# Decoder block on eight cores: the normalised tokens are transposed by crossbar DMA instead of TensorE

## The chip, the cores and the metric

The kernel runs on all 8 cores of one Trainium2 chip. Each core takes half of one of four sequences, 1024 tokens, and works alone: no core waits for another. The metric is the device time of the slowest core in microseconds (us), the median of several runs. The engines of a core are called PE (TensorE), DVE (VectorE), ACT (ScalarE), POOL (GpSimd) and SP (SyncE, which here only issues DMAs).

## The reference

One decoder block over hidden states of 2048 features. Four RMS norms feed matrix products; the fifth, the final one, gives the output.

```
u = rmsnorm(h, g_mix);  proj = u @ w_in           # q, k, v, z, xBC, dt and two gates
h = h + (sigmoid(g_a) * (attention @ w_attn_br) + sigmoid(g_s) * (ssd @ w_ssd_br)) @ w_o
f = rmsnorm(h, g_ffn);  h = h + (silu(f @ w_gate) * (f @ w_up)) @ w_down
h = h + sigmoid(rmsnorm(h, g_ple) @ w_ple_gate) * (p @ w_ple_proj)
return rmsnorm(h, g_final)
# rmsnorm(x, g) = x * rsqrt(mean(x*x) + eps) * g, over the 2048 features of a token
```

## The kernel before

All tiles lie in one SBUF buffer (`arena`), all PSUM tiles in eight banks (`pb`), so the profile's names are `arena` and `pb` almost everywhere, and most instructions carry line 114, that of the helper `P.I`. DMAs carry line 129 and are all issued by SP, in program order. There is no scheduler: every engine runs its instructions in the order in which the Python code emits them. The helper keeps for each tile its last writer and its readers, and puts the waits for them ahead of an instruction; `P.barrier()` makes every engine wait for everything that was issued before it.

The program is a chain of stages with a barrier between most of them. A core first runs a prefix over the half sequence before its own (norm, key and value of the last 128 tokens, convolution and state scan), then the main part over its own half: norm, q/k/v, attention, convolution and scan, gating, merge, `w_o`, norm, feed-forward, norm, per-layer gate, final norm. Weights come in 2 MB pieces (`acquire`, lines 334 to 369): SP loads piece i+2 and ACT casts piece i+1 while piece i is used, so that the weights of a stage are on their way before the stage begins.

Matrix products want the normalised tokens with the features on the partitions. Four stages make this transposed copy, `UT`, 16 blocks of 128 features by 1024 tokens in bf16, in eight tiles of 128 tokens:

- **n1** and **n2** are the two calls of `norm_from_dram` (lines 425 to 444), over the prefix (`xprev`) and over the core's own tokens (`x`). SP loads each tile of 1 MB into one of two buffers, `xs`.
- **n3** and **n4** are the two calls of `norm_from_H` (lines 1060 to 1073), ahead of the feed-forward and of the per-layer gate. The tokens are in SBUF already (`H`).

A tile goes through `norm_stage1` (lines 396 to 402): DVE clears an accumulator, ACT squares the tile and sums, ACT takes the root, DVE the reciprocal, and ACT writes the scaled tile in bf16 into one of two buffers, `ub`. Then `norm_stage2` (lines 404 to 414): PE transposes the 16 blocks of 128x128 into two PSUM banks, and DVE multiplies each bank by the norm's weight (a number per partition by now) and writes it into `UT`. The code emits stage 1 of tile t+1 ahead of stage 2 of tile t. No matrix product runs beside it: each of the four stages ends with a barrier.

The **final norm** (lines 1161 to 1179) has no transposition. Its loop is: clear, square, root, reciprocal, and then one DVE instruction that multiplies the tile by the reciprocal and by `gfb`, the weight copied to all partitions by a DMA of 1 MB; SP stores the result.

Of the kernel before, what the change touches and what calls it, by code (L numbers as in the profile page):

```python
# [7 lines left out]
F32 = mybir.dt.float32  # L8
# [30 lines left out]
class Prog:  # L39
# [201 lines left out]
def _cst_layout():  # L241
    names = [("ident", 128), ("tri", 128), ("ustr", 128), ("ones", 128), ("rotm", 128), ("amask", 256),
             ("amask0", 256), ("invf", 1), ("flag", 1), ("gmix", 16), ("gffn", 16), ("gple", 16), ("gssd", 16),
# [16 lines left out]
def build(NT, plan=None, stop_after=None):  # L260
# [14 lines left out]
    gfin_d = din("g_final", [D])  # L275
    WD = {k: din(k, list(v)) for k, v in WSPEC.items()}
# [7 lines left out]
    with st:  # L284
# [87 lines left out]
        t_UT = P.tiles("UT", NT)  # L372
# [22 lines left out]
        try:  # L395
            def norm_stage1(src, t_src, ub, t_ub, junk, t_junk):
# [5 lines left out]
                P.I("act", "activation", [t_src, t_ss], [t_ub], out=ub, in_=src, func=AF.Copy, scale=ss[:, 2:3])  # L402

            def norm_stage2(gname, ti, ub, t_ub):
                for hb in range(2):
                    pb, tb = bank("aux")
                    pv = pb[:].bitcast(BF16)
                    for k in range(8):
                        kc = hb * 8 + k
                        P.I("pe", "transpose", [t_ub, t_cb], [tb], inc=(k == 7), out=pv[:, k * 128:(k + 1) * 128],  # L410
                            in_=ub[:, kc * 128:(kc + 1) * 128], identity=identb)
                    P.I("dve", "tensor_tensor", [tb, t_cst], [t_UT[ti]], out=UT[:, hb * 8:(hb + 1) * 8, ti * 128:(ti + 1) * 128],
                        in0=pv.rearrange("p (k t) -> p k t", k=8),
                        in1=bc(C(gname, hb * 8, hb * 8 + 8).unsqueeze(2), [128, 8, 128]), op=ALU.mult)
# [10 lines left out]
            def norm_from_dram(x_dram, gname):  # L425
                m = A.mark()
                xs = [A.alloc([128, D], F32) for _ in range(2)]
# [6 lines left out]
                def s1(ti):  # L434
                    s = ti % 2
                    P.dma("sp", t_xs[s], DR, xs[s], x_dram[ti * 128:(ti + 1) * 128, :])
                    norm_stage1(xs[s], t_xs[s], ub[s], t_ub[s], junk, t_junk)
                s1(0)
                for ti in range(NT):
                    if ti + 1 < NT:  # L440
                        s1(ti + 1)
                    norm_stage2(gname, ti, ub[ti % 2], t_ub[ti % 2])
# [312 lines left out]
            norm_from_dram(xp_d, "gmix")  # L755
# [38 lines left out]
            norm_from_dram(x_d, "gmix")  # L794
# [265 lines left out]
            def norm_from_H(gname):  # L1060
                m = A.mark()
                ub = [A.alloc([128, D], BF16) for _ in range(2)]
# [3 lines left out]
                norm_stage1(H[:, 0, :], t_H[0], ub[0], t_ub[0], junk, t_junk)  # L1066
                for ti in range(NT):
                    if ti + 1 < NT:
                        s = (ti + 1) % 2
                        norm_stage1(H[:, ti + 1, :], t_H[ti + 1], ub[s], t_ub[s], junk, t_junk)  # L1070
                    norm_stage2(gname, ti, ub[ti % 2], t_ub[ti % 2])
# [3 lines left out]
            norm_from_H("gffn")  # L1075
# [41 lines left out]
            norm_from_H("gple")  # L1117
# [71 lines left out]
def _pack_cst(inp, hf, NT):  # L1189
# [37 lines left out]
    put("gmix", col(inp["g_mix"][0]))  # L1227
    put("gffn", col(inp["g_ffn"][0]))
    put("gple", col(inp["g_ple"][0]))
# [23 lines left out]
def make_in_maps(inp, NT):  # L1253
# [6 lines left out]
    shared = {k: np.ascontiguousarray(np.asarray(inp[k], np.float32)[0]) for k in WSPEC}  # L1260
    shared["g_final"] = np.ascontiguousarray(np.asarray(inp["g_final"], np.float32))
# [33 lines left out]
```

How the kernel before makes its waits and increments, by code:

```python
            def run(engname, e):  # L149
                for waits, fn, inc in self.ops[engname]:
                    for k, v in waits:
                        e.wait_ge(self.sems[k], v)
                    if fn is None:
                        continue
                    ins = fn(e)
                    if inc is None:
                        continue
                    if isinstance(inc, tuple):
                        ins.then_inc(self.sems[inc[1]], 16)
                    else:
                        ins.then_inc(self.sems[inc], 1)
```

## Time and profile before

| what | value |
|---|---|
| median of three runs | 3015.02 us (lowest 3014.63) |
| span of the profiled execution, slowest core (core 5) | 3010.5 us |
| spans of the 8 cores in it | 2994.6 to 3010.5 us |
| PE busy with matmuls, transpositions among them | 2467.6 us (82%) |
| ACT busy | 1244.3 us (41%) |
| DVE busy | 1160.4 us (39%) |
| POOL busy | 345.7 us (11%) |
| DMA queue of SP | 354.18 MB, 36.3% of 16 engines' span |

The span runs from the first to the last instruction of a core; the run's time is 4.5 us longer. Busy shares are means over stages that differ much: PE bounds the matrix products, but in a norm stage it has little to do. What a change in a norm stage is worth is read from that stage's own rows.

### The profile page before, as it was taken

The page shows a single profiled execution, that of the slowest core. Times are in us where ns is not written, and L with a number is a line of the kernel's source. Part 1 is how long each engine was busy: PE and PEld are TensorE (multiplying, and loading weights), DVE is VectorE, ACT ScalarE, POOL GpSimd, SP SyncE. Part 2 cuts the span into 40 slices and gives each one's busy share as a digit, 9 for nine tenths or more (in the row PEclk, how much of TensorE's full clock was granted, in tenths as well). Part 3 has the DMA queues.
Part 4 walks back from the last instruction along what each step waited for, and adds up shares of the span by engine and source line. Part 5 has one row for each costly group of instructions (what it writes and reads, how often), then busy time and mean ns, then how long its engine had stood idle before and what let it go on. Part 6 is the DMA issues. An engine that isn't in the chain of part 4 may idle for free.

```text
span 3010.5 us, 38705 instructions; the slowest of 8 cores (2994.6 to 3010.5 us)
## 1 busy us (share of the span) xinstructions
PE 2467.6 (82%) x13724; PEld 1280.1 (43%) x13724; DVE 1160.4 (39%) x1683; ACT 1244.3 (41%) x1372; POOL 345.7 (11%) x460
## 2 busy tenths in 40 slices
PE   1797359449976679899999878999999999995792
PEld 1444224234432234344444764444444444443571
DVE  3376444866778851111111221121303121215224
ACT  5554522785644445433333144323232333325333
POOL 0023100001258850010111000000000000000000
PEclk9997589569988789999999988999999999997896
DMA  4552322005500023254454724454444445431333
GB/s 146 176 163 90 116 67 81 1 11 159 166 29 1 1 73 124 70 165 151 145 168 131 245 73 138 142 161 147 153 155 147 161 141 166 140 126 46 109 127 126
DMA packets 299996, 356.65 MB, mean 118 GB/s; under 512 B 7456, under 2 KB 272800, under 8 KB 295584
## 3 DMA queue, kind: packets, MB, share of 16 engines
q1 hardware_dynamic: 299808, 354.18, 36.3%
q8 instruction: 113, 1.85, 0.3%
q14 instruction: 75, 0.61, 0.1%
HBM read 345.78 MB, written 8.39 MB: 118 GB/s over the span
## 4 chain that ended last, share of the span: by engine, by line
PE 63%; DVE 17%; issue 8%; ACT 6%; DMA 4%; POOL 1%; DVEq 1%; SPq 0%; ACTq 0%; POOLq 0%
PE pb L114 63%; DVE arena L114 17%; ACT arena L114 6%; POOL arena L114 1%; DMA arena<-w_o 1%; DMA arena<-w_in 1%; DMA arena<-x 1%; DVEq L152 1%; ACT L114 0%; DMA arena<-p 0%; DMA arena<-cst 0%; SPq L129 0%; DMA arena<-g_final 0%; ACTq L152 0%; DMA arena<-pos 0%
## 5 line engine op out<-in xcount | busy, mean ns | idle before, releaser
L114 PE MATMUL pb<-arena 128*128 128x512 bf16 (+7 forms) x13724 | 2467.6, 349 | 490.8 <-ACT arena L114 236.4
L114 PEld LDWEIGHTS pb<-arena 128*128 128x128 bf16 (+3 forms) x13724 | 1280.1, 106 | 1678.0 <-issue 659.9
L114 ACT ACTIVATE arena<-arena 128x512 bf16<-128x512 f32 (+7 forms) x611 | 893.2, 1474 | 899.5 <-PE pb L114 573.1
L114 DVE TENSOR_TENSOR arena<-pb,arena 128x512 f32<-128x512 f32 (+3 forms) x714 | 511.5, 721 | 1380.6 <-PE pb L114 1333.0
L114 ACT ACTIVATE arena<-pb 128x512 f32<-128x512 f32 (+6 forms) x573 | 327.2, 585 | 770.3 <-PE pb L114 708.4
L114 POOL TENSOR_TENSOR arena<-arena 128x512 f32<-128x512 f32 (+3 forms) x256 | 277.6, 1107 | 557.9 <-ACT arena L114 499.4
L114 DVE TENSOR_TENSOR arena<-arena 128x512 bf16<-128x512 bf16 (+7 forms) x323 | 253.9, 804 | 188.6 <-ACT arena L114 168.6
L114 DVE SCALAR_TENSOR_TENSOR arena<-arena 128x512 f32<-128x512 f32 (+4 forms) x288 | 224.7, 780 | 32.3 <-DVE arena L114 2.4
L114 POOL COPY arena<-arena 128x3 f32<-128x3 f32 x176 | 67.1, 385 | 731.1 <-ACT arena L114 697.0
L114 DVE TENSOR_SCALAR arena<-arena 128x512 f32<-128x512 f32 (+4 forms) x116 | 54.4, 471 | 54.7 <-ACT arena L114 52.3
L114 DVE TENSOR_TENSOR arena<-arena,pb 128x512 f32<-128x512 f32 (+1 forms) x96 | 63.0, 684 | 25.6 <-POOL arena L114 15.9
L114 DVE RECIPROCAL arena<-arena 128x1 f32<-128x1 f32 (+2 forms) x50 | 15.1, 305 | 130.7 <-ACT arena L114 129.9
L114 ACT ACT_TABLE_LOAD x18 | 23.1, 1283 | 89.2 <-DVE arena L114 62.7
L114 DVE TENSOR_REDUCE arena<-arena 128x16 f32<-128x4096 f32 x8 | 35.4, 4419 | 0.8
L114 ACT ACTIVATION_READ_ACCUMULATOR arena<-arena 128x1 f32 x168 | 31.4, 187 | 0.0
L114 DVE CAST arena<-arena 128x256 bf16<-128x256 f32 (+5 forms) x24 | 8.3, 348 | 24.5 <-DMA arena<-pos 10.9
L114 DVE MEMSET arena<- 128x1 f32 (+3 forms) x56 | 6.8, 122 | 3.0 <-ACT arena L114 1.2
L114 DVE COPY arena<-pb 128x256 bf16<-128x256 bf16 x8 | 2.3, 292 | 5.0 <-PE pb L114 5.0
L114 ACT ACTIVATE arena<-pb,arena 128x512 f32<-128x512 f32 x2 | 1.3, 683 | 0.0
L114 POOL MEMSET arena<- 128x4 f32 x24 | 0.8, 101 | 0.4 <-POOLq L265 0.4
L265 POOL MEMSET const-float32-0.0<- 128x1 f32 x1 | 0.1, 98 | 0.5 <-issue 0.5
L265 POOL MEMSET const-bfloat16-1.0<- 128x1 bf16 x1 | 0.1, 103 | 0.0
(2 smaller groups left out, 0.2 us busy)
## 6 DMA issues: line engine op xcount, KB each, us to landing
arena<-w_in SPq DMA_DIRECT2D x56, 2048.0 KB, 8.7
arena<-w_gate SPq DMA_DIRECT2D x22, 2048.0 KB, 9.6
arena<-w_up SPq DMA_DIRECT2D x22, 2048.0 KB, 9.9
arena<-w_down SPq DMA_DIRECT2D x20, 2048.0 KB, 9.1
arena<-x SPq DMA_DIRECT2D x16, 1024.0 KB, 7.4
arena<-w_ssd_br SPq DMA_DIRECT2D x8, 2048.0 KB, 8.2
arena<-w_o SPq DMA_DIRECT2D x8, 2048.0 KB, 10.1
arena<-w_ple_gate SPq DMA_DIRECT2D x8, 2048.0 KB, 8.4
```

Source lines behind the costliest of these rows:

```text
L114: return self.op(eng, lambda e, name=name, kw=kw: getattr(e, name)(**kw), reads, writes, inc)
L152: e.wait_ge(self.sems[k], v)
L265: nc = bass.Bass("TRN2", target_bir_lowering=False)
```

## The change

The weights of the four norms are no longer columns of the constant table. Each norm stage begins with a DMA that copies its weight row (2048 numbers) to all 128 partitions, 1 MB in SBUF, as the final norm does already. ACT's scaled copy goes; DVE writes `ub` with one `scalar_tensor_tensor`, tile times reciprocal times weight. The 16 PE transpositions and the two DVE multiplications of a tile go too: SP issues one transposing DMA that reads `ub` (128 tokens x 2048 features) and writes the tile's 16 blocks of `UT`. `UT`'s tiles get DMA semaphores.

```
+    def dma_t(self, eng, out_t, in_t, out_ap, in_ap):
+        waits = self._collect_waits(eng, [in_t], [out_t])
...
+            return e.dma_start_transpose(out=out_ap, in_=in_ap)
...
-        t_UT = P.tiles("UT", NT)
+        t_UT = P.tiles("UT", NT, dma=True)
...
-                P.I("act", "activation", [t_src, t_ss], [t_ub], out=ub, in_=src, func=AF.Copy, scale=ss[:, 2:3])
-
-            def norm_stage2(gname, ti, ub, t_ub):
-                for hb in range(2):
-                    pb, tb = bank("aux")
-                    pv = pb[:].bitcast(BF16)
-                    for k in range(8):
-                        kc = hb * 8 + k
-                        P.I("pe", "transpose", [t_ub, t_cb], [tb], inc=(k == 7), out=pv[:, k * 128:(k + 1) * 128],
-                            in_=ub[:, kc * 128:(kc + 1) * 128], identity=identb)
-                    P.I("dve", "tensor_tensor", [tb, t_cst], [t_UT[ti]], out=UT[:, hb * 8:(hb + 1) * 8, ti * 128:(ti + 1) * 128],
...
+                P.I("dve", "scalar_tensor_tensor", [t_src, t_ss, t_gb], [t_ub], out=ub, in0=src, scalar=ss[:, 2:3], in1=gb, op0=ALU.mult, op1=ALU.mult)
+
+            def norm_stage2(ti, ub, t_ub):
+                P.dma_t("sp", t_UT[ti], t_ub, UT[:, :, ti * 128:(ti + 1) * 128], ub)
+
+            def load_gain(dram):
+                gb = A.alloc([128, D], F32)
+                t_gb = P.tile("gainb", dma=True)
+                P.dma("sp", t_gb, DR, gb, dram.partition_broadcast(128))
+                return gb, t_gb
...
             def norm_from_H(gain_d):
                 m = A.mark()
+                gb, t_gb = load_gain(gain_d)
```

On SP, at the program's start (n1), the loads of `xprev` stood one behind the other. The rows are a piece of the difference:

```order
-L129 DMA arena<-cst 128x1437
-L129 DMA arena<-xprev 128x2048 x8
+L193 UNCONDITIONAL_BRANCH
+L129 DMA arena<-cst 128x1389
+L129 DMA arena<-g_mixr 128x2048
+L129 DMA arena<-xprev 128x2048 x2
+L143 DMA_TRANSPOSE arena<-arena 128x16x128
+L129 DMA arena<-xprev 128x2048
```

Now the weight row comes ahead of the first load, and from the third load on each load stands behind a transposing DMA on the same queue; n2 has the same order with `x`.

On SP at n3, between the weights that were loaded ahead and those that the feed-forward asks for next, again a piece of the difference:

```order
 L129 DMA arena<-w_gate 128x16x256
 L129 DMA arena<-w_up 128x16x256
+L129 DMA arena<-g_ffnr 128x2048
+L143 DMA_TRANSPOSE arena<-arena 128x16x128 x8
 L129 DMA arena<-w_gate 128x16x256
 L129 DMA arena<-w_up 128x16x256
```

Where SP had nothing to issue in this stage, it now has the weight row and eight transposing DMAs.

On DVE, the first tiles of n1 before the change, with what each row waits for (`E_act`, `E_pe`, `E_dve`: an engine's progress; `D` and a number: a DMA semaphore):

```order
L114 MEMSET arena 128x1
L114 RECIPROCAL arena<-arena 128x1 [waits E_act]
L114 MEMSET arena 128x1
L114 RECIPROCAL arena<-arena 128x1 [waits E_act]
L114 TENSOR_TENSOR arena<-pb,arena 128x8x128 [waits E_pe]
L114 TENSOR_TENSOR arena<-pb,arena 128x8x128 [waits E_pe,E_dve]
```

And after it, at the same place (`D11` is the weight row, `D12` and `D13` are the two `xs` buffers, `D3` is the transposing DMA of the first tile):

```order
L114 MEMSET arena 128x1
L114 RECIPROCAL arena<-arena 128x1 [waits E_act]
L114 SCALAR_TENSOR_TENSOR arena<-arena 128x2048 [waits D12,E_dve,D11]
L114 MEMSET arena 128x1
L114 RECIPROCAL arena<-arena 128x1 [waits E_act]
L114 SCALAR_TENSOR_TENSOR arena<-arena 128x2048 [waits D13,E_dve]
L114 MEMSET arena 128x1
L114 RECIPROCAL arena<-arena 128x1 [waits E_act]
L114 SCALAR_TENSOR_TENSOR arena<-arena 128x2048 [waits D12,E_dve,D3]
```

The clear of tile t+1 now stands behind the large DVE instruction of tile t, and from the third tile on that instruction waits for the transposing DMA of two tiles before, which reads the same `ub` buffer.

## Rows read from the trace of the kernel before

**Rows 1.** The page's chain that ended last: shares of the span by engine.
```profile
PE 63%; DVE 17%; issue 8%; ACT 6%; DMA 4%; POOL 1%; DVEq 1%; SPq 0%; ACTq 0%; POOLq 0%
```

**Rows 2.** Busy time by stretch: n1, n2, n3 and n4, core 5.
```profile
core 5: us, PE busy (x) PEld busy (x) DVE busy (x) ACT busy (x) POOL busy (x), PEclk, DMA share, GB/s
15.80:62.70 46.90, 14.92 (x128) 13.02 (x128) 20.59 (x31) 35.56 (x33) 0.00 (x0) 1.00 0.37 135
319.60:374.30 54.70, 14.92 (x128) 13.02 (x128) 20.58 (x32) 35.55 (x33) 0.00 (x0) 0.50 0.41 154
1779.00:1825.40 46.40, 14.92 (x128) 13.02 (x128) 20.53 (x31) 35.56 (x34) 0.00 (x0) 0.52 0.00 1
2740.10:2786.40 46.30, 14.92 (x128) 13.02 (x128) 20.52 (x31) 35.56 (x33) 0.00 (x0) 0.54 0.00 1
```

**Rows 3.** Timeline of n3: start us, us, engine, operation [idle before <-what ended it].
```profile
1779.09 1.91 ACT L114 ACTIVATE arena<-arena 128x2048 bf16<-128x2048 f32 x1 [11.51 <-DVE arena L114]
...
1816.58 1.91 ACT L114 ACTIVATE arena<-arena 128x2048 bf16<-128x2048 f32 x1 [0.46 <-DVE arena L114]
...
1819.38 2.00 ACT L114 ACTIVATE arena<-arena 128x2048 bf16<-128x2048 f32 x1 [0.41 <-DVE arena L114]
...
1821.63 1.86 PE L114 MATMUL pb<-arena 128*128 128x128 bf16 x16 [3.40 <-ACT arena L114]
1822.75 2.55 DVE L114 TENSOR_TENSOR arena<-pb,arena 128x1024 bf16<-128x1024 bf16 x2 [1.03 <-PE pb L114]
...
1825.45 14.83 PE L114 MATMUL pb<-arena 128*128 128x512 bf16 x60 [1.95 <-DVE arena L114]
```

**Rows 4.** Timeline of the final norm, some of its tiles.
```profile
2962.07 1.91 ACT L114 ACTIVATE arena<-arena 128x2048 bf16<-128x2048 f32 x1 [7.05 <-DVE arena L114]
...
2966.86 2.35 DVE L114 SCALAR_TENSOR_TENSOR arena<-arena 128x2048 f32<-128x2048 f32 x1 [0.86 <-DMA arena<-g_final]
...
2974.55 1.91 ACT L114 ACTIVATE arena<-arena 128x2048 bf16<-128x2048 f32 x1 [2.84 <-DVE arena L114]
...
2977.38 2.35 DVE L114 SCALAR_TENSOR_TENSOR arena<-arena 128x2048 f32<-128x2048 f32 x1 [0.17 <-DVE arena L114]
...
3003.86 2.35 DVE L114 SCALAR_TENSOR_TENSOR arena<-arena 128x2048 f32<-128x2048 f32 x1 [0.17 <-DVE arena L114]
```

**Rows 5.** The page's DMA issues: count, KB each, median us from issue to landing.
```profile
arena<-xprev SPq DMA_DIRECT2D x8, 1024.0 KB, 4.9
...
y<-arena SPq DMA_DIRECT2D x8, 1024.0 KB, 3.9
...
arena<-p SPq DMA_DIRECT2D x8, 128.0 KB, 2.3
```

**Rows 6.** DMA queues from 84.0 to 85.0 us: rest of a load in 128-byte pieces.
```profile
DMA packets 1394, 0.18 MB, mean 177 GB/s; under 512 B 1394, under 2 KB 1394, under 8 KB 1394
```

**Rows 7.** DMA rate in 40 slices from 319.6 to 331 us: two loads of x.
```profile
GB/s 0 0 0 115 115 0 201 287 402 460 402 402 374 431 431 460 402 460 431 402 431 431 402 316 0 0 0 0 0 0 0 0 0 0 0 0 0 0 0 0
```

**Rows 8.** Timeline of n1's start, and of n2 where ACT waits, and n2's end.
```profile
15.81 1.91 ACT L114 ACTIVATE arena<-arena 128x2048 bf16<-128x2048 f32 x1 [5.00 <-DVE arena L114]
...
19.84 3.80 ACT L114 ACTIVATE arena<-arena 128x2048 bf16<-128x2048 f32 x2 [0.36 <-DVE arena L114]
...
324.74 1.91 ACT L114 ACTIVATE arena<-arena 128x2048 bf16<-128x2048 f32 x1 [5.20 <-DMA arena<-x]
...
328.76 3.80 ACT L114 ACTIVATE arena<-arena 128x2048 bf16<-128x2048 f32 x2 [0.36 <-DVE arena L114]
...
338.10 1.91 ACT L114 ACTIVATE arena<-arena 128x2048 bf16<-128x2048 f32 x1 [2.70 <-DMA arena<-x]
...
374.30 0.33 SPq L129 DMA_DIRECT2D arena<-pos  x1
```

**Rows 9.** Busy time by stretch behind n1 and n3, columns as in rows 2.
```profile
82.00:100.00 18.00, 11.41 (x148) 9.22 (x148) 3.50 (x12) 6.28 (x9) 0.00 (x0) 1.00 0.49 141
1825.00:1829.00 4.00, 3.55 (x9) 1.31 (x10) 0.31 (x1) 3.60 (x1) 0.00 (x0) 0.51 0.63 193
```

More of the change, by code:

```diff
@@ L131, in dma, with fn @@
         return ev
+    def dma_t(self, eng, out_t, in_t, out_ap, in_ap):
+        waits = self._collect_waits(eng, [in_t], [out_t])
+        k = out_t.dsem
+        self.semval[k] += 16
+        ev = (k, self.semval[k])
+        in_t.readers.append(ev)
+        out_t.last_w = ev
+        out_t.readers = []
+        def fn(e, out_ap=out_ap, in_ap=in_ap):
+            return e.dma_start_transpose(out=out_ap, in_=in_ap)
+        self.ops[eng].append((waits, fn, ("DMA", k)))
+        return ev
     def wait_on(self, eng, ev):
@@ L275, in build @@
     gfin_d = din("g_final", [D])
+    gmix_d = din("g_mixr", [D])
+    gffn_d = din("g_ffnr", [D])
+    gple_d = din("g_pler", [D])
     WD = {k: din(k, list(v)) for k, v in WSPEC.items()}
@@ L395, in build, with norm_stage1 @@
         try:
-            def norm_stage1(src, t_src, ub, t_ub, junk, t_junk):
+            def norm_stage1(src, t_src, ub, t_ub, junk, t_junk, gb, t_gb):
                 ss, t_ss = stat_slot()
@@ L441, in norm_from_dram @@
                         s1(ti + 1)
-                    norm_stage2(gname, ti, ub[ti % 2], t_ub[ti % 2])
+                    norm_stage2(ti, ub[ti % 2], t_ub[ti % 2])
                 A.reset(m)
@@ L754, in build @@
             t_scr = P.tile("scr")
-            norm_from_dram(xp_d, "gmix")
+            norm_from_dram(xp_d, gmix_d)
             stop_here("norm1")
@@ L793, in build @@
             t_QT = P.tiles("QT", NT)
-            norm_from_dram(x_d, "gmix")
+            norm_from_dram(x_d, gmix_d)
             stop_here("norm2")
@@ L1058, in build, with norm_from_H @@
             stop_here("wo")
-            def norm_from_H(gname):
+            def norm_from_H(gain_d):
                 m = A.mark()
+                gb, t_gb = load_gain(gain_d)
                 ub = [A.alloc([128, D], BF16) for _ in range(2)]
@@ L1069, in norm_from_H @@
                         s = (ti + 1) % 2
-                        norm_stage1(H[:, ti + 1, :], t_H[ti + 1], ub[s], t_ub[s], junk, t_junk)
-                    norm_stage2(gname, ti, ub[ti % 2], t_ub[ti % 2])
+                        norm_stage1(H[:, ti + 1, :], t_H[ti + 1], ub[s], t_ub[s], junk, t_junk, gb, t_gb)
+                    norm_stage2(ti, ub[ti % 2], t_ub[ti % 2])
                 A.reset(m)
                 P.barrier()
-            norm_from_H("gffn")
+            norm_from_H(gffn_d)
             P.barrier()
@@ L1115, in build @@
             stop_here("ffn")
-            norm_from_H("gple")
+            norm_from_H(gple_d)
             pT = A.alloc([128, 2, TK], BF16)
@@ L1260, in make_in_maps @@
     shared = {k: np.ascontiguousarray(np.asarray(inp[k], np.float32)[0]) for k in WSPEC}
+    for src, dst in (("g_mix", "g_mixr"), ("g_ffn", "g_ffnr"), ("g_ple", "g_pler")):
+        shared[dst] = np.ascontiguousarray(np.asarray(inp[src], np.float32)[0])
     shared["g_final"] = np.ascontiguousarray(np.asarray(inp["g_final"], np.float32))
```

13 lines of the change are left out of this document (4 added, 9 removed).

## The prediction

> **What bounds the kernel now.** I read the chain that ended last first: PE carries 63% of the span and DVE 17% [rows 1], so the end is set by matrix products in most places. The change touches none of them. It touches the four stages that make `UT`, so I read those next, stretch by stretch [rows 2]: 46.9, 54.7, 46.4 and 46.3 us, 194 us of the span in all. In them PE is busy for 14.9 us, DVE for 20.6 and ACT for 35.6: none is full, they wait for each other in a ring. The rows of n3 show it [rows 3]: square on ACT (1.91 us), root, reciprocal on DVE, scaled copy on ACT (2.00), and only then PE's 16 transpositions (1.86) and DVE's two multiplications (2.55). PE's and DVE's part of a tile lies beside ACT's work on the next one; from the first square to the last are 37.49 us for seven tiles, a table load among them. What PE and DVE do alone is the tail of the last tile: its copy ends at 1821.38 and the feed-forward's first matmul starts at 1825.45, 4.07 us. So what is removed from PE is worth almost nothing by itself: 14.9 us of PE a stage lie beside ACT except for that tail.
>
> **What takes its place.** After the change a tile is: clear, square, root, reciprocal, one DVE instruction over 2048 columns, transposing DMA. All but the last step is the loop of the final norm, and its rows [rows 4] give the price: the DVE instruction takes 2.35 us (with 4-byte output there, 2-byte here; I take it as equal), from the first to the last of the eight are 3003.86 - 2966.86 = 37.00 us, 5.29 a tile. Taking the copy from ACT does not shorten the tile, because the next tile's clear stands behind the large DVE instruction, and ACT's next square waits for the clear (2.84 us of waiting ahead of a square). The loop was set by ACT's two passes, now it is set by one pass on each of two engines in turn.
>
> **The transposing DMA.** The trace has none, so I bound it. It moves 128 x 2048 x 2 bytes = 0.524 MB from SBUF to SBUF. Call O the time for which it holds the DMA queue, and T = O + 2.0 us its time from issue to landing; the 2.0 is what the smallest loads need beside their bytes (128 KB land after 2.3 us, 0.3 of it bytes at 400 GB/s [rows 5, 7]). Lower bound: all bytes at 400 GB/s, O = 1.3. Upper bound: 1394 pieces of 128 bytes took 1 us, 0.72 ns each [rows 6]; if the output were written in runs of 32 bytes, 16384 of them, O = 11.8. The nearest row is the one with short pieces: they moved at 177 GB/s, and a row of a 128x128 block is 256 bytes. 0.524 MB at that rate are 3.0 us. I take O = 3.0, T = 5.0.
>
> The Trainium skill (DMA: Bandwidth & Descriptors, section Latency and other measured facts) gives a transposing DMA 261 GB/s where its middle dimension is not contiguous. By an estimate from that page O would be 2.0 and the sum below +17; no row here shows it.
>
> **The sum, stage by stage.**
>
> n3: the weight row is issued as the stage begins. In the final norm the first large DVE instruction started 4.79 us after the first square, 0.86 of it waiting for the same kind of load [rows 4]. So it starts at 1779.09 + 4.79 = 1783.88, the eighth ends 37.00 + 2.35 later, at 1823.23. The transposing DMA then lands at T + 0.1, and 0.15 for the barrier: PE starts at 1828.5 for 1825.45 [rows 3]. That is +3.0, or simply +O. Seven of the eight DMAs are hidden: `ub` has two buffers, so DVE waits only if a DMA takes longer than 5.29 + (5.29 - 2.35) = 8.2 us to land. n4 the same: +O, +3.0.
>
> n1: there the loads stand behind the DMA in SP's queue. The load of tile t+2 is issued once tile t has been read, now behind tile t's transposing DMA. It lands after 0.4 (a second issue, 0.33 for that of pos [rows 8]) + O + 4.9 [rows 5], and from there square to the end of the DVE instruction takes 2979.73 - 2974.55 = 5.2 [rows 4]. Two tiles take O + 10.5 = 13.5 us in place of 10.6. Three such pairs follow the first two tiles: 5.3 + 3 x 13.5 - 37.0 = +8.8. The start is unchanged: ACT's first square waits for DVE there, not for a load [rows 8], and the weight row comes meanwhile. The tail: the first large DVE instruction starts where the first copy did, at 19.84, so without waits for loads the last one ends at 59.19 and the stage, with T + 0.25, at 64.44 for 62.7 [rows 2]: +1.7. n1: +10.5, in general 4 O - 1.5.
>
> n2: the same pairs and tail; the weight row (1 MB, 2.6 us at 400 GB/s [rows 7]) stands ahead of the first load, which ACT waits for: first square at 327.3, DVE instruction 4.02 later [rows 8], its last end at 331.4 + 2.35 + 45.8 = 379.5, stage end at 384.8 for 374.3 [rows 8]. The wait of 2.70 us for a later load that was there is swallowed by this. n2: +10.5.
>
> Hidden otherwise: ACT loses 32 copies of 2.0 us and PE 512 transpositions, neither of which ended a wait except as told. The barriers gain eight semaphores each, some tenths of a us. The clock: PE now rests in these stages. Behind n3 it already started at 0.51 of full speed, 1.2 GHz, although PE had transposed up to there [rows 9], so nothing is lost at n3 or n4. Behind n1 it ran at 1.00 [rows 9]; were it at 1.2 GHz, the 11.4 us of PE there would at most double. I take 0 and keep +11 as a bound.
>
> Sum: 2 O + 2 (4 O - 1.5) = 10 O - 3 = **+27 us** for O = 3.0: a span of 3038, and on the median, which is 4.5 us above the span, **3042 us**. For O = 1.3 it is +10. The formula holds to O = 5.3; from there the queue itself sets the tile in n3 and n4 (O a tile) and in n1 and n2 (O + 2.6 a tile), and each further us costs 8 a stage, 32 in all.
>
> **Rivals.**
>
> *The transposing DMAs become the bound.* For it: the trace has nothing like them, and the upper price is 11.8. Against: short pieces alone do not make it. It decides from O = 5.6, where 50 + 32 x 0.3 = +60 us is 2%. At O = 8 it is 50 + 32 x 2.7 = +136, 3151 us; at 11.8 +258, 3273 us. Chance 0.29.
>
> *The 16 blocks of a tile go one after another, each with its own latency.* The smallest latency in the rows is that of the stores of y, 3.9 less 2.6 for the bytes = 1.3 us [rows 5]; 16 of them are 21 us a tile, 50 + 32 x 15.7 = +552, 3567 us. For it: nothing but the unknown way in which one instruction makes 16 blocks. Against: ordinary DMAs overlap 128 pieces and more. Chance 0.07. The Trainium skill (VectorE: DVE Perf Modes, section The three transpose paths) lists 1309 ns for one 128x128 block by DMA and 390 ns by TensorE, which speaks against the change. Paid 16 times over, that figure is, as an estimate from that page, 21 us a tile as well; whether the blocks overlap it does not say, and no row here shows it.
>
> *Faster.* If ACT ran ahead of DVE, a tile would cost only DVE's 2.6 us in place of 5.29, 7 x 2.7 = 19 us less in n3 and in n4, and loads permitting in n1 and n2: 60 us or more, 2955 us. Against it stands the clear behind the DVE instruction, and the final norm, whose loop has it and takes 5.29 [rows 4]. Chance 0.02.
>
> **Numbers.** The forecast case (O from 1.3 to 5.6, +10 to +60 us) has 0.62, its own range 3025 to 3075. 2%, about what a measurement of this kernel can tell from no change, is 60 us. So faster 0.02, same 0.62, slower 0.29 + 0.07 = 0.36. The range reaches down to 3020 (a little under O = 1.3, for latencies shorter than 2.0) and up to 3190 (O = 9.2), which leaves out the serial blocks, the upper end of the first rival and the faster case, some 0.2.
>
> **What would show it.** Right: the large DVE instructions of n3 start 5.3 us apart; transposing DMAs land about 5 us after issue; ACT's squares in n1 and n2 wait for `xprev` and `x`, two tiles taking 13 to 14 us; first feed-forward matmul about 3 us later in its stage; 512 fewer matmuls. Wrong: DVE instructions of n3 more than 6 us apart, waiting for a DMA of `arena` into `arena` (first rival; some 20 apart for the second); squares of n1 not waiting for loads (then transposing DMAs do not hold the queue, and the sum falls to about +10); SP held by the issue itself; matmuls behind n1 at half clock.

## The result, and the profile after

The changed kernel takes 3041.61 us, median of its runs (3038.42 to 3045.45), beside 3015.02 us for the kernel before on the same chip: a ratio of 1.0087, with a 95% interval of 1.0073 to 1.0102. That is 26.6 us more, and less than 2%. Some runs fall into a slower state, as one of the four of the kernel before did (3235.0 us); the medians and ratios of this text leave them out. The profiled execution is the longest of the runs, 3045.45 us; its slowest core, core 4, has a span of 3043.9 us. The mean span of the eight cores went from 3003.5 to 3032.2 us, by 28.7.

The page of the changed kernel: busy time, share of the span and instructions of each engine, and the chain that ended last, to be read beside [rows 1].

```profile
PE 2395.1 (79%) x13020; PEld 1227.9 (40%) x13212; DVE 1159.5 (38%) x1651; ACT 1181.8 (39%) x1340; POOL 342.7 (11%) x460
...
PE 61%; DVE 17%; issue 8%; ACT 6%; DMA 5%; POOL 1%; SPq 1%; DVEq 1%; ACTq 0%; POOLq 0%
```

The chain hardly moved: DMA has one point more, SP's queue one, PE two less. The stages have to be read one by one. Busy time by stretch on core 4, n1, then n3, then n4, and last 18 us behind n1, with the columns of [rows 2]:

```profile
19.00:78.50 59.50, 0.00 (x0) 0.00 (x0) 20.18 (x23) 16.34 (x22) 0.00 (x0) 1.00 0.74 177
1804.50:1853.50 49.00, 0.00 (x1) 0.14 (x3) 20.18 (x23) 20.14 (x26) 0.00 (x0) 0.54 0.52 107
2769.00:2817.80 48.80, 0.00 (x0) 0.00 (x0) 20.18 (x23) 19.67 (x26) 0.00 (x0) 0.52 0.52 108
...
96.00:114.00 18.00, 11.56 (x148) 9.41 (x148) 3.51 (x12) 6.94 (x7) 0.00 (x0) 1.00 0.54 156
```

PE has nothing to do in the four stages now, ACT fell from 35.6 us a stage to 16 to 20, DVE stayed at 20. None of these savings shortened a stage. From the first square, n3 takes 49.0 us to the first matmul and n4 48.8 us to the issue of the first load of `p`, for 46.4 and 46.3 before [rows 2, 3]. As means of the eight cores n3 went from 46.5 to 48.7 and n4 from 46.3 to 48.8.

The timeline of n3, from which the tile loop is read:

```profile
1804.53 1.91 ACT L114 ACTIVATE arena<-arena 128x2048 bf16<-128x2048 f32 x1 [11.50 <-DVE arena L114]
...
1809.18 2.35 DVE L114 SCALAR_TENSOR_TENSOR arena<-arena 128x2048 bf16<-128x2048 f32 x1 [0.72 <-DMA arena<-g_ffnr]
...
1811.62 38.31 SPq L143 DMA_TRANSPOSE arena<-arena  x8
...
1816.71 0.06 DVE L114 MEMSET arena<- 128x1 f32 x1
1816.88 1.91 ACT L114 ACTIVATE arena<-arena 128x2048 bf16<-128x2048 f32 x1 [2.84 <-DVE arena L114]
...
1819.70 2.35 DVE L114 SCALAR_TENSOR_TENSOR arena<-arena 128x2048 bf16<-128x2048 f32 x1 [0.17 <-DVE arena L114]
...
1846.18 2.35 DVE L114 SCALAR_TENSOR_TENSOR arena<-arena 128x2048 bf16<-128x2048 f32 x1 [0.17 <-DVE arena L114]
1853.00 0.37 SPq L129 DMA_DIRECT2D arena<-w_gate  x1
...
1853.50 4.90 PE L114 MATMUL pb<-arena 128*128 128x512 bf16 x11 [50.21 <-DMA arena<-arena]
```

The eight large DVE instructions lie 37.00 us from first to last (1846.18 - 1809.18), to the hundredth what the final norm showed before [rows 4]. The clear stands behind the DVE instruction and ends ACT's wait for it, 2.84 us, the same number as in [rows 4]. Behind the last of them, from 1848.53, the stage waits for its last transposing DMA, and PE starts 4.97 us later.

One transposing DMA of n3 by itself: the DMA rate in 40 slices of 0.125 us from 1811 to 1816 us, its packets, and its time from issue to landing.

```profile
GB/s 0 0 0 0 0 0 0 0 0 0 0 0 0 0 45 211 221 211 217 223 211 197 209 227 213 221 215 213 223 219 213 184 203 228 87 4 0 0 0 0
DMA packets 2080, 0.52 MB, mean 105 GB/s; under 512 B 2080, under 2 KB 2080, under 8 KB 2080
...
arena<-arena SPq DMA_TRANSPOSE x1, 4.3
```

It moves its half megabyte in pieces of 256 bytes (0.524 MB / 2048, and 32 packets more) and at 213 GB/s, which is 2.46 us on the queue. Its first bytes move 1.2 us after the issue, and it lands 0.6 us behind the last, 1.85 us beside the bytes in all. So O is 2.46 and T is 4.3 us.

In n1 the loads are late. SP's issues, DVE's and ACT's rows at its start:

```profile
22.14 1.94 SPq L143 DMA_TRANSPOSE arena<-arena  x1
...
24.27 0.94 SPq L129 DMA_DIRECT2D arena<-xprev  x1
...
27.35 5.24 SPq L143 DMA_TRANSPOSE arena<-arena  x1
32.75 0.47 SPq L129 DMA_DIRECT2D arena<-xprev  x1
32.94 1.91 ACT L114 ACTIVATE arena<-arena 128x2048 bf16<-128x2048 f32 x1 [8.38 <-DMA arena<-xprev]
...
35.77 2.35 DVE L114 SCALAR_TENSOR_TENSOR arena<-arena 128x2048 bf16<-128x2048 f32 x1 [0.17 <-DVE arena L114]
...
78.51 0.33 SPq L129 DMA_DIRECT2D arena<-pos  x1
```

The third tile's load is issued 2.13 us behind the transposing DMA of the first, and ACT's square starts 8.67 us behind the load. The waits of n1 in one row (us in all, times, longest), and the issues of the whole kernel (count, KB each, median us to landing; for `xprev` it was 4.9 in [rows 5]):

```profile
ACT arena L114 <- DMA arena<-xprev: 32.0, 6, 8.4
```
```profile
arena<-arena SPq DMA_TRANSPOSE x32, 4.3
...
arena<-xprev SPq DMA_DIRECT2D x8, 1024.0 KB, 7.3
```

Six of the eight squares wait for `xprev`, 32 us together (27.8 in the mean of the eight cores). As a mean of the eight cores, the issue of `pos` that ends n1 moved from 61.99 to 74.10 us, +12.1, and n2, from its first issue to its issue of `pos`, grew from 53.61 to 68.38 us, +14.8.

### The profile page after: what moved, and what is told of

It is laid out like the page before. It is cut to its first block, busy times and chain, and to the rows that moved or that the text cites. A ratio compares the mean times of both kernels' runs of the same rounds, so it can differ in the third digit from the quotient of the medians.

```text
span 3043.9 us, 37469 instructions; the slowest of 8 cores (3021.4 to 3043.9 us)
## 1 busy us (share of the span) xinstructions
PE 2395.1 (79%) x13020; PEld 1227.9 (40%) x13212; DVE 1159.5 (38%) x1651; ACT 1181.8 (39%) x1340; POOL 342.7 (11%) x460
## 4 chain that ended last, share of the span: by engine, by line
PE 61%; DVE 17%; issue 8%; ACT 6%; DMA 5%; POOL 1%; SPq 1%; DVEq 1%; ACTq 0%; POOLq 0%
PE pb L114 61%; DVE arena L114 17%; ACT arena L114 6%; POOL arena L114 1%; DMA arena<-w_o 1%; DMA arena<-x 1%; DMA arena<-w_in 1%; DMA arena<-xprev 1%; DMA arena<-arena 1%; SPq L143 1%; DVEq L166 1%; DMA arena<-p 0%; ACT L114 0%; SPq L129 0%; DMA arena<-cst 0%
## 5 line engine op out<-in xcount | busy, mean ns | idle before, releaser
L114 PE MATMUL pb<-arena 128*128 128x512 bf16 (+7 forms) x13020 | 2395.1, 350 | 596.0 <-DVE arena L114 269.5
L114 PEld LDWEIGHTS pb<-arena 128*128 128x128 bf16 (+2 forms) x13212 | 1227.9, 105 | 1762.9 <-issue 747.4
L114 ACT ACTIVATE arena<-arena 128x512 bf16<-128x512 f32 (+8 forms) x579 | 829.7, 1445 | 975.4 <-PE pb L114 570.4
L114 DVE TENSOR_TENSOR arena<-pb,arena 128x512 f32<-128x512 f32 (+4 forms) x650 | 433.3, 671 | 1373.0 <-PE pb L114 1326.2
L114 DVE SCALAR_TENSOR_TENSOR arena<-arena 128x512 f32<-128x512 f32 (+3 forms) x320 | 300.0, 937 | 39.3 <-DVE arena L114 6.6
L114 DVE TENSOR_REDUCE arena<-arena 128x16 f32<-128x4096 f32 x8 | 35.4, 4420 | 0.8
## 6 DMA issues: line engine op xcount, KB each, us to landing
arena<-w_o SPq DMA_DIRECT2D x8, 2048.0 KB, 10.6
```

What stands on the lines that cost most here:

```text
L114: return self.op(eng, lambda e, name=name, kw=kw: getattr(e, name)(**kw), reads, writes, inc)
```

## Experiments

The theory has two parts. In n1 and n2 the loss comes from the loads, which now stand behind transposing DMAs on one queue and arrive late; in n3 and n4 the loss is the landing of the last transposing DMA alone, and ACT's lost pass gains nothing because the next clear stands behind DVE's large instruction. The rivals are: the transposing DMAs fill the queue; the crossbar itself is slow; the loss lies in DVE's larger share of the work, wherever the transposition is made. Where nothing else is said, the diffs are against the changed kernel. Lengths of n1 and n2 are means of eight cores, in the manner of the last section.

**e2: two stages alone.** n1 and n2 as before (`te_stage1` and `te_stage2` are the two functions of the kernel before), n3 and n4 by DMA.

```diff
-                    norm_stage1(xs[s], t_xs[s], ub[s], t_ub[s], junk, t_junk, gb, t_gb)
+                    te_stage1(xs[s], t_xs[s], ub[s], t_ub[s], junk, t_junk)
-                    norm_stage2(ti, ub[ti % 2], t_ub[ti % 2])
+                    te_stage2("gmix", ti, ub[ti % 2], t_ub[ti % 2])
```

> Only n3 and n4 are changed; n1 and n2 stay as before (scaled copy on ACT, TensorE transposes, weight at the evacuation). Theory: n3 and n4 cost the landing of the last transposing DMA alone, 2.2 to 2.6 us each, so the time is 5 us above before, 1.0016; the other 20 to 25 us of the change lie in n1 and n2. Rival (the loss is in the loop that ACT and DVE now share, the same in all four stages): 12 us or more above before, 1.004.

Measured: 1.0022 (1.0011 to 1.0033), some 6.6 us of the 26.6. n1 ends at 61.84 and n2 takes 53.67 us, as before. So some three quarters of the loss are in n1 and n2.

**e1 and e12: the load first.** The load of tile t+2 is issued ahead of the transposing DMA of tile t, so it never stands behind that.

```diff
-                    P.dma("sp", t_xs[s], DR, xs[s], x_dram[ti * 128:(ti + 1) * 128, :])
...
+                load(0)
+                load(1)
                 s1(0)
                 for ti in range(NT):
                     if ti + 1 < NT:
                         s1(ti + 1)
+                    load(ti + 2)
                     norm_stage2(ti, ub[ti % 2], t_ub[ti % 2])
```

> The changed kernel, but in n1 and n2 SP issues the load of tile t+2 ahead of the transposing DMA of tile t. Theory (n1 and n2 lose their 10 to 15 us each because each load stands behind a transposing DMA in SP's queue): the wait for a load nearly goes, a load lands within 6 us of its issue, n1 and n2 each get 8 to 12 us shorter, the time falls by about 20 us against the changed kernel, to 1.002 of before. Rival (loads and transposing DMAs hinder each other through the DMA engines, whatever their order): the DMA engines move the same bytes in the same time, n1 and n2 keep their length, 1.007 or more.

In e1 n1 ended at 68.7 us and n2 took 63.1. The time is that of e12, which is the same kernel:

> The kernel of e1 again, timed: each load of tile t+2 is issued ahead of the transposing DMA of tile t. If the two stages with loads (n1 and n2) are each about 5.3 us shorter than in the changed kernel, as e1's trace showed, and nothing else moves, the time is about 3042 - 10.6 = 3031 us, a ratio of 1.005 to the kernel before. The rival, that the order on SP's queue is the whole loss of n1 and n2, asks for -20 us or more: 3021, a ratio of 1.002 or less. If the order costs nothing that reaches the end, 1.0085.

Measured in e12: 1.005 (1.0032 to 1.0068), 3029.1 us, 12 us under the changed kernel. n1 ends at 68.12 and n2 takes 62.67 us: 6.0 and 5.7 us shorter, less than the 8 to 12 expected of e1. SP's queue in n1 shows what the order bought, and what it did not:

```profile
21.81 0.33 SPq L129 DMA_DIRECT2D arena<-xprev  x1
22.19 6.48 SPq L143 DMA_TRANSPOSE arena<-arena  x1
28.89 0.41 SPq L129 DMA_DIRECT2D arena<-xprev  x1
29.34 5.14 SPq L143 DMA_TRANSPOSE arena<-arena  x1
34.68 0.42 SPq L129 DMA_DIRECT2D arena<-xprev  x1
```

The load that was issued at 28.89, by itself (count, KB, us to landing):

```profile
arena<-xprev SPq DMA_DIRECT2D x1, 1024.0 KB, 5.8
```

With a load in flight ahead of it, each issue of a transposing DMA holds SP for 5 to 6.8 us, and the next load, though first in the order of its tile, is issued behind that. What ends the hold shows in the rows: the load of 28.89 lands at 34.7, the issue behind it ends at 34.48, and only then is the next load issued. In all 96 cases of n1 and n2 on the eight cores such an issue ends 0.1 to 0.4 us before the landing of the load ahead. So the loads follow one another singly, and SP is issuing for 96% of the time from the second to the sixth transposing DMA of n1, 6.0 to 6.1 us a tile. The order on the queue is thus 12 of the 27 us that n1 and n2 lost, not all.

**e7: a third buffer for the loads.** Each load may be issued a tile earlier; the order on the queue stays as in the change.

```diff
-                xs = [A.alloc([128, D], F32) for _ in range(2)]
+                xs = [A.alloc([128, D], F32) for _ in range(3)]
...
-                junk = A.alloc([128, D], BF16)
+                junk = A._view(sj["off"], 1024, [128, D], BF16, D)
...
+                for ti in range(3):
+                    load(ti)
                 for ti in range(NT):
...
+                    load(ti + 3)
```

> The changed kernel with three load buffers in n1 and n2 in place of two (the scrap output of the squares moves to an idle buffer to make room). If the load's latency behind a transposing DMA is what a tile waits for, a load has one more tile of time, a tile costs 5.3 us again, n1 ends at about 64 us and n2 takes 57: 20 us below the changed kernel, 1.002 of before. If the DMA queue itself is full, with a load of 1 MB and a transposing DMA taking 6.1 us a tile together, n1 ends at about 69 and n2 takes 63, as with the loads first: 11 us below, 1.005.

Measured: 1.0024 (1.0013 to 1.0035). n1 ends at 65.78 and n2 takes 59.31 us, so n1 and n2 lose 9.5 us together for 26.9 in the changed kernel. On core 5 ACT waits for a load once in n1:

```profile
ACT arena L114 <- DMA arena<-xprev: 3.7, 1, 3.7
```

That is one of the better cores: on the eight these waits come to 0 to 16.9 us, 9.0 in the mean, for 27.8 in the changed kernel. So the loads' lateness is most of what costs in n1 and n2: the same bytes and the same transposing DMAs on the same queue cost a third when a load has a tile more of time.

**e4: a plain copy in place of the transposition.** The DMA moves the same half megabyte within SBUF, in the same pieces; the transposition is left out.

```diff
-            return e.dma_start_transpose(out=out_ap, in_=in_ap)
+            return e.dma_start(out=out_ap, in_=in_ap.rearrange("p (k t) -> p k t", k=16))
```

> The changed kernel with each transposing DMA replaced by a plain DMA that copies the same 0.52 MB from the same buffer into the same part of UT in pieces of 256 bytes; the transposition is left out. Theory (a transposing DMA is priced by its 2048 pieces of 256 bytes, at about 215 GB/s): the copy moves as slowly, holds the queue 2.4 us and lands after about 4.3 us, as the transposing DMA does. Rival (the crossbar is what slows it): the copy goes near 400 GB/s and lands after about 3.2 us.

Measured: 3037.0 us in one run. In n3 the copy lands like the transposing DMA, in n1 SP is held for less:

```profile
arena<-arena SPq DMA_DIRECT2D x8, 512.0 KB, 4.1
```
```profile
27.68 0.61 SPq L143 DMA_DIRECT2D arena<-arena  x1
28.44 2.38 SPq L129 DMA_DIRECT2D arena<-xprev  x1
35.76 0.60 SPq L143 DMA_DIRECT2D arena<-arena  x1
```

4.1 us to landing for 4.3: the price is that of moving the bytes within SBUF in 256-byte pieces, and the crossbar adds 0.2. Whether it is the shortness of the pieces or the way from SBUF to SBUF that makes the price, no run separates. What belongs to the transposition is the issue: SP is held for 0.6 us by a copy, and for 1.3 to 2.0 by a transposing DMA with nothing else in flight (5.24 in the row of n1 above, behind a load). In the changed kernel it matters little. Two tiles of n1, counted from the second to the eighth DVE instruction and meaned over eight cores, take 13.7 us with copies and 14.3 with transposing DMAs.

**e3: the loads on another queue.** POOL issues them, so that they wait for no transposing DMA on SP.

```diff
-                    P.dma("sp", t_xs[s], DR, xs[s], x_dram[ti * 128:(ti + 1) * 128, :])
+                    P.dma("pool", t_xs[s], DR, xs[s], x_dram[ti * 128:(ti + 1) * 128, :])
```

> The changed kernel, with the loads of xprev and x issued by POOL instead of SP, each as soon as its buffer is free, so that no load waits for SP to issue a transposing DMA. If SP's issue is what holds the loads back, n1 and n2 shrink as in the run with the loads first, to 1.002 of before. If the load is late because its packets share the 16 DMA engines with those of a transposing DMA, loads take 7 us or more as now and the time stays near 1.008.

Measured: 1.034 (1.0323 to 1.0356), slower by far, which no theory had said. The DMA view of 40 us within n1, on core 7:

```profile
DMA packets 4786, 3.48 MB, mean 87 GB/s; under 512 B 4499, under 2 KB 4499, under 8 KB 4499
...
arena<-xprev POOLq DMA_DIRECT2D x3, 1024.0 KB, 28.3
arena<-arena SPq DMA_TRANSPOSE x3, 29.6
```

Both kinds crawl. The short packets pass at 4499 / 40 = 112 a us, for 2080 / 2.46 = 846 when a transposing DMA is alone, and the two queues together move 87 GB/s. The Trainium skill (DMA: Bandwidth & Descriptors, section Queues, rings and completion order) says that a DMA engine takes turns between its queues, packet by packet, a packet there being several descriptors. The counts do not test this rule: 4499 short and 287 long pieces passed, 15.7 to 1, and a tile has 2080 and 128 of them, 16 to 1, so that any order would give about this ratio. Nor is POOL's queue slow beside SP's as such: from 2.5 to 16 us, before the first transposing DMA, the two moved 279 GB/s together. The profile calls POOL's queue `software_dynamic` and SP's `hardware_dynamic`; a second queue of SP's kind was not tried. What makes both slow stays open.

**e5: half of the change.** The weight is multiplied in by DVE ahead of the transposition, as in the change, but TensorE transposes as before, and DVE copies out of PSUM.

```diff
-                P.dma_t("sp", t_UT[ti], t_ub, UT[:, :, ti * 128:(ti + 1) * 128], ub)
+                for hb in range(2):
...
+                    P.I("dve", "tensor_copy", [tb], [t_UT[ti]], out=UT[:, hb * 8:(hb + 1) * 8, ti * 128:(ti + 1) * 128],
+                        in_=pv.rearrange("p (k t) -> p k t", k=8))
```

> One half of the change alone: the weight is multiplied in on DVE ahead of the transposition, but TensorE transposes and DVE copies the two banks of a tile into UT. Theory: DVE now has 2.35 + 2.5 us a tile, one behind the other, and the next tile's clear stands behind both, so that a tile costs 7.8 us in place of 5.3 and the four stages 18 us more each than before: about 3085 us, 1.023 of before. Rival (the copies lie in the time in which DVE waits for ACT): 5.3 us a tile, 1.003.

Measured: 3041.47 us in one run, for 3016.7 before on the same chip, nearly as much as the whole change costs. The rows of n3:

```profile
1800.77 2.35 DVE L114 SCALAR_TENSOR_TENSOR arena<-arena 128x2048 bf16<-128x2048 f32 x1
1803.04 1.48 DVE L114 COPY arena<-pb 128x1024 bf16<-128x1024 bf16 x2
1807.40 2.35 DVE L114 SCALAR_TENSOR_TENSOR arena<-arena 128x2048 bf16<-128x2048 f32 x1
```

A tile is 6.63 us. I had expected 7.8, with copies at the price of the multiplications they replace (2.55 for two [rows 3]); they took 1.48. n3 takes 55.1 us, from its first square at 1790.90 to PE at 1845.98, n1 ends at 69.76, and n2 takes 62.77. So of the two halves of the change, the weight on DVE, with DVE's copies out of PSUM, lengthens all four stages, by 7.8 to 9.2 us each; the DMA takes most of that back in n3 and n4 (49.0 us) and adds to it in n1 and n2.

**e6: the clears ahead.** The changed kernel, with the eight accumulators of a stage cleared as it begins, so that no clear stands behind a large DVE instruction.

```diff
+            def clear_all():
+                for _ in range(NT):
+                    ss, t_ss = stat_slot()
+                    P.I("dve", "memset", [], [t_ss], ap=ss[:, 0:1], constant=0.0)
+                    pre.append((ss, t_ss))
...
-                ss, t_ss = stat_slot()
-                P.I("dve", "memset", [], [t_ss], ap=ss[:, 0:1], constant=0.0)
+                ss, t_ss = pre.pop(0)
```

> The changed kernel, with the eight accumulators of a norm stage cleared at its beginning, so that no clear stands behind a large DVE instruction. Theory: in n3 and n4 ACT runs ahead, and a tile costs 3.4 us in place of 5.3: the DVE instruction of tile t waits for the transposing DMA of tile t-2 (4.3 us to landing, 2.35 for the instruction, two tiles in 6.9 us); 6 tiles save 1.9 us each, 11 us a stage. n1 and n2 stay, since there the loads set the pace: 22 us below the changed kernel, 1.001 of before. Rival (something else holds the loop at 5.3 us, as ACT's and DVE's access to the same tile): no change, 1.008.

Measured: 0.9997 (0.9985 to 1.0009), 27 us less than the changed kernel. n1 and n2 are as long as without it (74.02 and 68.56 us). In n3 the DVE instructions start so:

```profile
1803.35 2.35 DVE L114 SCALAR_TENSOR_TENSOR arena<-arena 128x2048 bf16<-128x2048 f32 x1 [0.65 <-DMA arena<-g_ffnr]
1805.88 2.35 DVE L114 SCALAR_TENSOR_TENSOR arena<-arena 128x2048 bf16<-128x2048 f32 x1
1810.64 2.35 DVE L114 SCALAR_TENSOR_TENSOR arena<-arena 128x2048 bf16<-128x2048 f32 x1 [2.33 <-DMA arena<-arena]
1813.23 2.35 DVE L114 SCALAR_TENSOR_TENSOR arena<-arena 128x2048 bf16<-128x2048 f32 x1 [0.17 <-DVE arena L114]
1817.62 2.35 DVE L114 SCALAR_TENSOR_TENSOR arena<-arena 128x2048 bf16<-128x2048 f32 x1 [1.97 <-DMA arena<-arena]
```

Two tiles take 6.98 us instead of 10.6, and what ends the wait is now a transposing DMA: with two buffers of `ub`, DVE may not write the third copy before the first has been read. This is the landing time that the longer loop had hidden.

**e8 and e10: the clears with four `ub`, and the clears alone.** e8 is e2 with the clears ahead and four buffers of `ub` in n3 and n4. e10 is the kernel before with the clears ahead in its four stages, so that it shows what of e8 is the DMA.

```diff
-                ub = [A.alloc([128, D], BF16) for _ in range(2)]
-                t_ub = P.tiles("ubh", 2)
+                clear_all()
+                ub = [A.alloc([128, D], BF16) for _ in range(4)]
+                t_ub = P.tiles("ubh", 4)
```

> n1 and n2 as before the change; n3 and n4 with transposing DMAs, the accumulators cleared at the start, and four buffers for the normalised tokens in place of two. Theory: the wait for the DMA of two tiles before goes, a tile costs DVE's 2.6 to 2.8 us or the DMA queue's 2.5 to 3, and n3 and n4 take 31 to 33 us in place of 46.4: 28 us below before, 0.990. If SP or the crossbar cannot take a transposing DMA each 2.8 us, a tile stays at 3.5 and the stages at 35.5: 20 us below before, 0.993.

> The kernel before the change, with only the eight accumulators of each of the four stages cleared at its start: the control for the gain of the run with clears ahead in n3 and n4. Theory (the gain comes from two engines with one pass each, which the change makes possible and the early clears let loose): here ACT still has two passes a tile with the reciprocal's wait between them, 2.0 + 0.3 + 0.4 + 2.0, a tile falls from 5.26 to 4.85 us at best, 3 us a stage and about 10 in all: 0.997. Rival (the early clears alone are worth it): 0.989.

Measured: e8 0.9884 (0.986 to 0.9908), 2983.5 us; e10 0.996 (0.9943 to 0.9977). n3 of e8:

```profile
1781.06 2.35 DVE L114 SCALAR_TENSOR_TENSOR arena<-arena 128x2048 bf16<-128x2048 f32 x1 [1.01 <-DMA arena<-g_ffnr]
...
1799.04 2.35 DVE L114 SCALAR_TENSOR_TENSOR arena<-arena 128x2048 bf16<-128x2048 f32 x1 [0.17 <-DVE arena L114]
```
```profile
1783.49 19.91 SPq L143 DMA_TRANSPOSE arena<-arena  x8
...
1806.00 0.38 SPq L129 DMA_DIRECT2D arena<-w_gate  x1
```

Eight DVE instructions in 17.98 us, 2.57 a tile, and the stage takes 30.0 us for 49.0 in the changed kernel. The clears alone are worth 12 us to the kernel before, because there ACT's two passes remain: a tile of its n3 takes 4.7 us, and the stage 43.1 in the mean of the cores. To e2 the clears and the buffers are worth (1.0022 - 0.9884) x 3015 = 42 us.

**e11: all four stages by DMA, with everything that helped.** Clears ahead, three load buffers, four `ub` in n3 and n4: the edits of e6, e7 and e8 together.

> All four stages by transposing DMA, with the clears ahead everywhere, three load buffers in n1 and n2 and four buffers for the normalised tokens in n3 and n4. If n1 and n2 are bounded by the DMA queue, which has 2.6 us of load and 2.5 of transposing DMA for each tile, a tile costs 5.1 to 5.5 us there, n1 ends at 62 to 64 us and n2 takes 55 to 58: 3 to 6 us above the run with n1 and n2 by TensorE, 0.990. If they are bounded by latency, a tile falls to 4.5 us, n1 ends at 57: 0.986.

Measured: 0.9916 (0.9894 to 0.9939). n1 ends at 65.52 and n2 takes 58.96 us, longer than either theory had it and no shorter than in e7, though DVE was set free. The DMA view from 25 to 61 us, within n1 on core 0 (packets; kind of queue: packets, MB, share of 16 engines; issues):

```profile
DMA packets 13584, 8.50 MB, mean 236 GB/s; under 512 B 12942, under 2 KB 12942, under 8 KB 12942
...
q1 hardware_dynamic: 13582, 8.48, 94.3%
...
arena<-xprev SPq DMA_DIRECT2D x4, 1024.0 KB, 6.3
arena<-arena SPq DMA_TRANSPOSE x6, 7.7
```

By this figure, 94%, the queue looks full. But the figure counts packets that run side by side (from 31.4 to 31.95 us it is 127.6%), and in 6 of 40 slices of the window the engines were busy for less than half. Alone, a load and a transposing DMA hold the queue for 2.6 [rows 7] + 2.46 = 5.1 us a tile, 10.1 for two; two tiles took 12.2 (from the second to the eighth DVE instruction, mean of the cores), where DVE alone would need 5.2. The 2 us above the sum of the two go with SP's hold, as in e12: in all 80 cases the issue of a transposing DMA behind a load ends 0.1 to 0.4 us before that load lands, so that the next load is issued only then. Load follows load after 6.0 to 6.6 us by core, with SP issuing for 96% of that time. That this hold sets the pace is read from the traces; no run has three load buffers without it.

**e9: the DMA where nothing loads, TensorE where it does.** n3 and n4 as in e8; in n1 and n2 TensorE transposes, with the weight ahead on DVE, three load buffers, and the PSUM read half by ACT and half by DVE; the weight row behind the first load; clears ahead everywhere, in the final norm too.

```diff
+                    if hb == 0:
+                        P.I("act", "activation", [tb], [t_UT[ti]], out=dst, in_=src, func=AF.Copy)
+                    else:
+                        P.I("dve", "tensor_copy", [tb], [t_UTb[ti]], out=dst, in_=src)
```

> n3 and n4 by transposing DMA with clears ahead and four buffers; n1 and n2 by TensorE, but with the weight multiplied in ahead on DVE, one bank of a tile copied out by ACT and one by DVE, clears ahead and three load buffers, the weight row behind the first load; clears ahead in the final norm too. Theory: a tile of n1 and n2 costs DVE 0.2 + 2.35 + 0.75 us and ACT 2.1 + 0.3 + 1.0, 3.9 with the hops; n1 gets 9 us shorter, n2 11, the final norm 14 (2.35 + 3.9 us to store, two tiles in 6.5): 35 us below the run with only n3 and n4 changed, about 2947 us, 0.977. If the loads at 1 MB in 3 us and the stores set the pace instead, 20 us below it, 0.982.

Measured: 0.9792 (0.975 to 0.9834), 2947.5 us, faster than both kernels. Rows of its final norm, whose clears stand ahead now, beside [rows 4]:

```profile
2914.41 2.35 DVE L114 SCALAR_TENSOR_TENSOR arena<-arena 128x2048 f32<-128x2048 f32 x1 [1.71 <-DMA arena<-g_final]
...
2936.57 2.35 DVE L114 SCALAR_TENSOR_TENSOR arena<-arena 128x2048 f32<-128x2048 f32 x1 [0.49 <-DMA y<-arena]
```

22.16 us for the eight instead of 37.00, and the stores of `y` end the waits. The sum by stages against the kernel before: n1 51.18 - 61.99 = -10.8, n2 43.20 - 53.61 = -10.4, n3 and n4 29.9 and 29.7 us for 46.5 and 46.3, -33.2 together, the final norm with what follows its first issue 34.4 for 48.4 = -14.0 (all means of the cores): -68.4 us, and the mean spans differ by 68.0.

Times and lengths in us, means of the eight cores:

| kernel | ratio to before | n1 ends | n2 | n3 |
|---|---|---|---|---|
| before | 1 | 62.0 | 53.6 | 46.5 |
| changed | 1.0087 | 74.1 | 68.4 | 48.7 |
| e12, load first | 1.005 | 68.1 | 62.7 | 48.7 |
| e7, three load buffers | 1.0024 | 65.8 | 59.3 | 48.8 |
| e2, n3 and n4 alone | 1.0022 | 61.8 | 53.7 | 48.9 |
| e6, clears ahead | 0.9997 | 74.0 | 68.6 | 35.4 |
| e10, before with clears ahead | 0.996 | 59.8 | 51.8 | 43.1 |
| e11, all together | 0.9916 | 65.5 | 59.0 | 29.8 |
| e8, n3 and n4, clears, four `ub` | 0.9884 | 61.6 | 53.2 | 29.9 |
| e9, DMA in n3 and n4, TensorE in n1 and n2 | 0.9792 | 51.2 | 43.2 | 29.9 |

## Why the prediction was right

**The sum.** Forecast were +27 us, 3042 us; measured are 3041.6, +26.6 by the medians and +28.7 by the mean span. The 4.5 us between span and time are no fixed amount: in the profiled run of the changed kernel they are 1.5 (3045.45 for 3043.9), and the rest is the difference between one run and another. The terms did not come out as closely as the sum:

| term | forecast | measured, mean of 8 cores |
|---|---|---|
| n3 | +3.0 | +2.2 |
| n4 | +3.0 | +2.5 |
| n1 | +10.5 | +12.1 |
| n2 | +10.5 | +14.8 |
| elsewhere | 0 | 28.7 - 31.6 = -2.9 |

**O and T.** The nearest row, pieces of 128 bytes at 177 GB/s [rows 6], was the right one to take: 213 GB/s, O = 2.46 for 3.0, T = 4.3 for 5.0. e4 shows that the transposition is not what sets the price; that the length of the pieces is, stays an argument. The Trainium skill's 261 GB/s for this case (DMA: Bandwidth & Descriptors, section Latency and other measured facts) was too fast by the same trace; its sum of +17 would have missed by some 10 us. The 2.0 us beside the bytes were 1.85.

**n3 and n4.** The step that the DVE loop is the final norm's, with the copy taken from ACT gaining nothing, holds exactly: 37.00 us. That it is the clear which ties ACT to DVE was an inference from the order of the rows; e6 and e8 show it by taking the clear away. The seven hidden DMAs were hidden as said (no DVE instruction of n3 waits for one), and e6 shows the cover: with the loop at 2.6 us, two `ub` no longer hide them.

**n1 and n2.** The mechanism was the one told: loads behind transposing DMAs, squares waiting for `xprev` and `x`, a pair of tiles longer than 10.6. e7 shows that the loads' lateness is the cause. The step that was mis-sized is the pair, "0.4 + O + 4.9" and then 5.2: 13.5 us forecast, 13.0 by the formula with the measured O, and 14.3 measured in both stages. The second issue did not follow after 0.4 us but after 2.13, since a transposing DMA holds SP for 1.9 us. e4, where it holds SP for 0.6, comes to 13.7 in n1 and 13.6 in n2. So some 0.6 us of the excess of 1.3 over the formula are SP's hold; the other 0.7 are in both kernels, where loads and DMAs share the queue, and I did not take them apart. From the first to the eighth DVE instruction that makes 48.1 us in n1 and 48.0 in n2 for 45.8 forecast. Against that, the tail of n1 came out about 0.7 shorter, as T did: 10.5 + 2.3 - 0.7 = 12.1. n2 has 1.1 us more from the choice of core: the 54.7 us from which I worked were those of core 5, and the mean of before is 53.6. Its first DVE instruction starts 12.5 us after the stage's first issue for 11.7 forecast, because the first load lands 0.7 us later behind the weight row than forecast, and its tail is 0.2 longer and not shorter (7.8 us for 7.6). That makes 10.5 + 2.2 + 1.1 + 0.8 + 0.2 = 14.8.

**What cancelled.** n1 and n2 together came out 5.9 us over the forecast, n3 and n4 1.3 under, and 2.9 us came back elsewhere: 1.5 between n1's end and n2's start, the rest between n2's end and the final norm. Which instructions gave that back I did not follow. It is no fixed gain: in e2 the stretch from n2's end to the final norm is 7.9 us longer than before, 2.9 more than n3 and n4. Two errors of the sum cancelled as well: with the measured O its formula, 10 O - 3, gives +21.6, so that the O taken too large made up for the pair taken too short. So a few us between the stages vary from kernel to kernel, and the sum came out closer than its terms partly by luck.

**The signs named ahead.** DVE instructions 5.3 us apart: yes. Landing after about 5 us: 4.3. Two tiles in 13 to 14 us: 14.3, a little over. First feed-forward matmul 3 us later: 2.2. Of the signs of error, one came true in part: SP is held by the issue itself, for 1.3 to 5.2 us. In the changed kernel it cost only what e4 shows; in e11 and e12 the traces show it setting the pace. The clock behind n1 stayed at 1.00, 2.4 GHz, though PE had run no matmul from the start to 97.95 us, and the 11.6 us of PE there are the 11.4 of [rows 9]; the bound of +11 was not called on.

**The rivals.** The transposing DMAs as the bound needed O = 5.6, and O is 2.46; e11 comes nearest to a full queue, once everything else is out of the way, and even there the traces show SP's hold setting the pace. The serial blocks fall with 16 blocks in 2.46 us. The Trainium skill's 1309 ns for one block by DMA (VectorE: DVE Perf Modes, section The three transpose paths) is therefore not paid 16 times over, which by an estimate from that page would be 21 us. The faster rival did not come, for the reason given, and e8 shows that its mechanism was priced well: 7 x 2.7 = 19 us less in n3 and in n4 were named, and n3 went from 49.0 to 30.0 us. "Loads permitting" in n1 and n2 was the right reserve: e11 gets nothing there beyond what e7 has.

## What to carry to other kernels

When work is taken from an engine that is not alone in its loop, look for the smallest instruction by which the loop is still closed: here a clear of 0.06 us behind a large DVE instruction withheld 27 us of gain from the change. A transposing DMA of half a megabyte holds its queue for 2.46 us, much as a plain copy within SBUF in the same pieces does, and lands 4.3 us after its issue; it belongs where its queue is otherwise idle and where there are buffers enough to cover the landing (n3 and n4), not where each tile also has to be loaded from the same queue (n1 and n2). One comparison is missing: no run gives n3 and n4 to TensorE with the care that e9 takes in n1 and n2. There a tile took 3.9 to 4.0 us, for 2.57 in e8's n3, so by an estimate from these rows the DMA is worth some 10 us a stage. Before a half-good change is given up, cost it stage by stage: the version with DMA in two stages and TensorE in the other two is 3% faster than the change as it was made (0.9792 / 1.0087 = 0.971); 14 us of that come from the clears in the final norm, which the change does not touch.

## What the runs showed that I had not expected

- Loads issued by POOL beside transposing DMAs issued by SP moved 87 GB/s together, and both landed after 28 to 30 us (e3); on SP's queue alone n1 of the changed kernel moved 177 GB/s, and in e11, at 236 GB/s, they landed after 6.3 and 7.7.
- A plain copy within SBUF in 256-byte pieces costs the same as the transposing DMA, 4.1 us to landing for 4.3 (e4).
- The issue of a transposing DMA holds SP for 1.3 to 2.0 us when nothing else is in flight, and for 5 to 6.8 us behind a load of 1 MB (e12), until just before that load lands; a load's own issue holds it for 0.4, and a plain copy's for 0.6 even with a load in flight (e4).
- DVE copies two banks of 128x1024 out of PSUM in 1.48 us (e5), where the multiplication by the weight over the same shape takes 2.55 for two [rows 3].
